# Order of the expert weight loads in a one-layer decoder step with 32 experts

### What does this kernel compute?

```python
def moe_ffn(x, w_router, b_router, w_gate, b_gate, w_up, b_up, w_down, b_down):
    ...
    logits = (xt @ w_router + b_router).astype(jnp.float32)
    top_val, top_idx = lax.top_k(logits, TOP_K)          # TOP_K = 4 of N_EXPERTS = 32
    top_w = jax.nn.softmax(top_val, axis=-1)
    ...
    def expert_block(args):
        tok, e = args
        xb = xt[tok]
        g = xb @ w_gate[e] + b_gate[e]                   # w_gate, w_up, w_down: (32, 1024, 1024) f32
        u = xb @ w_up[e] + b_up[e]
        g = jnp.minimum(g, SWIGLU_LIMIT)
        u = jnp.clip(u, -SWIGLU_LIMIT, SWIGLU_LIMIT)
        return (g * jax.nn.sigmoid(SWIGLU_ALPHA * g) * (u + 1.0)) @ w_down[e] + b_down[e]
    ...
    out = jnp.zeros_like(xt).at[row_tok].add(rows.astype(xt.dtype))

def trunk(x, p, ...):
    ...                                                  # S5 and mLSTM branches, merged
    h = h + (merged @ w_out[i].astype(jnp.float32)).astype(h.dtype)
    h = h + moe_ffn(rmsnorm(h, g_ffn[i]), w_router[i], b_router[i], w_gate[i], ...)
    gate = jax.nn.sigmoid(rmsnorm(h, g_ple[i]) @ w_ple_gate[i])
    h = h + gate * (p[i] @ w_ple_proj[i])
    y = rmsnorm(h, g_final)
```

### What was edited?

The loading loop is turned: one round of it now loads slot 0 for expert p+2 and then slots 2 to 10 for expert p+1, where before a round loaded all six slots for one expert. The first half of gate of expert 1 doesn't use the ring: its 2 MB are loaded early into a new buffer and three buffers that are free by then, and TensorE reads them from there. The first pair is written out of the loops, with the biases of down scattered from four copies of their table. The last pair is written out too, without the gather for a next expert, and its scatter starts behind the first half of the last result. At the end of the kernel the third tile (64 tokens of 1024) is worked on as 128 rows of 512, and a small matmul adds the two halves of its sums of squares; that takes a copy of g_final in the same form. The core of the diff:

```diff
+BIAS = 0
+FIRST, SECOND = 0, 1
...
+        ahead = sb("ahead", [P, D])
...
+        BT_row = BT[:, :].rearrange("p a j q -> p (a j q)")
+        AHEAD = [[ahead[:, 0:512], ahead[:, 512:D]], [BT_row[:, 0:512], BT_row[:, 512:D]],
+                 [zz(D, 512), zz(D + 512, 512)], [rows[:, 0:512], att[:, 0:512]]]
...
+            sp.wait_ge(rows_out, 16)
+            for i, dst in enumerate((ahead[:, :], BT_row, zz(D, D))):
+                sp.dma_start(dst, wexp[0][1, 0, :, i, :]).then_inc(ahead_full, 16)
+            for hf in range(2):
+                sp.dma_start(AHEAD[3][hf], wexp[0][1, 0, :, 3, 512 * hf:512 * hf + 512]).then_inc(ahead_full, 16)
             sp.wait_ge(out_done, 5)
             for s in (8, 10):
                 load_first(s)
-            def load_pass(e, n):
-                for s in range(0, RING, 2):
-                    wait_read(sp, s, n)
-                    sp.dma_start(w4(s), wexp[s // 4][bass.ds(e, 1), s % 4 // 2].rearrange("a p i n -> (a p) i n")).then_inc(slot_full[s], 16)
-
-            with sp.Fori(1, NE) as p:
-                load_pass(p, p)
+
+            def load_slot(s, e, n, beyond=0):
+                wait_read(sp, s, n)
+                sp.dma_start(w4(s), wexp[s // 4][beyond:][bass.ds(e, 1), s % 4 // 2].rearrange("a p i n -> (a p) i n")).then_inc(slot_full[s], 16)
+
+            with sp.Fori(0, NE - 2) as p:
+                load_slot(0, p, p + 1, 2)
+                for s in range(2, RING, 2):
+                    load_slot(s, p, p + 1, 1)
+            for s in range(2, RING, 2):
+                load_slot(s, NE - 1, NE - 1)
             sp.wait_ge(cnt_ready, 1)
             extra = sp.value_load(cnt_i[0:1, 0:1], min_val=0, max_val=EXTRA)
             with sp.If(extra > 0):
                 with sp.Fori(0, extra) as q:
                     e = sp.value_load(cnt_i[0:1, bass.ds(q + 1, 1)], min_val=0, max_val=NE - 1)
-                    load_pass(e, q + NE)
+                    load_slot(0, e, q + (NE - 1))
+                    for s in range(2, RING, 2):
+                        load_slot(s, e, q + NE)
...
-            with act.Fori(MID, NR) as p:
+            with act.Fori(MID, NR - 1) as p:
                 pair_act(p)
             act.wait_ge(cnt_ready, 1)
             extra = act.value_load(cnt_i[0:1, 0:1], min_val=0, max_val=EXTRA)
+            experts_act(NE - 2)
+            gather_act(NE - 1)
+            down_act(NE - 2)
+            y_act(NE - 2, 0)
+            experts_act(NE - 1)
             with act.If(extra > 0):
                 with act.Fori(0, extra) as q:
-                    gather_act(q + (NE + 1))
+                    down_act(q + (NE - 1))
+                    y_act(q + (NE - 1), 1)
+                    gather_act(q + NE)
                     experts_act(q + NE)
-                    down_act(q + NE)
-                    y_act(q + NE, 0)
+            down_act(extra + (NE - 1))
+            y_act(extra + (NE - 1), 1)
...
             def project(n, s0, srcT, dst, done, biased):
                 for k in range(KD):
                     s = s0 + k // 2
-                    if k % 4 == 0:
-                        pe.wait_ge(slot_full[s], n * 16 + 16 * (USED0[s] + 1))
+                    from_ahead = n is SECOND and s0 == 0 and k < 4
+                    if from_ahead and k == 0:
+                        pe.wait_ge(ahead_full, 16 * 5)
+                    elif k % 4 == 0:
+                        loads = USED0[s] + (0 if s == 0 and n is not FIRST else 1)
+                        pe.wait_ge(slot_full[s], n * 16 + 16 * loads)
                     for hf in range(2):
+                        weights = AHEAD[k][hf] if from_ahead else w3(s, 2, D)[:, k % 2, 512 * hf:512 * hf + 512]
                         last = mm_(dst[64 * hf:64 * hf + 64, :], srcT[:, (k % 4) * P + 64 * (k // 4):(k % 4) * P + 64 * (k // 4) + 64],
-                                   w3(s, 2, D)[:, k % 2, 512 * hf:512 * hf + 512], start=not biased and k == 0, stop=k == KD - 1)
-                    if k % 4 == 3:
+                                   weights, start=not biased and k == 0, stop=k == KD - 1)
+                    if k % 4 == 3 and not from_ahead:
                         last.then_inc(pair_free[s // 4] if k < KD - 1 else done, 1)
...
+            def scatter_bias():
+
+                pe.wait_ge(y_ready, 1)
+                pe.wait_ge(pw_ready, 1)
+                pe.wait_ge(acc_add, 2)
+                for m in range(4):
+                    tt, hf, r = m // 2, m % 2, slice(NE * m, NE * m + NE)
+                    mm_(bank[BIAS_BANK[m]][:, :], p_all[r, tt * P:tt * P + P], yb[r, 512 * hf:512 * hf + 512], start=True, stop=True).then_inc(sc_done, 1)
...
-            with pe.Fori(0, MID) as p:
+            pair(BIAS)
+            with pe.Fori(1, MID) as p:
                 pair(p)
             ple_rest()
-            with pe.Fori(MID, NR) as p:
+            with pe.Fori(MID, NR - 1) as p:
                 pair(p)
             pe.wait_ge(cnt_ready, 1)
             extra = pe.value_load(cnt_i[0:1, 0:1], min_val=0, max_val=EXTRA)
-            scatter(NR, 4 * NR + 1)
-            scatter_last(NR)
+
+            def finish(n):
+                hidden_T(n + (NE - 1))
+                weights_T(n + NR)
+                down(n + (NE - 1))
+                scatter(n + NR, n * 2 + (4 * NR + 1), True)
+                scatter_last(n + NR)
+
+            gate_up(NE - 2, NE - 1, NR - 1)
+            gather(NR, 1)
+            hidden_T(NE - 2)
+            gather_T(NE - 1)
+            scatter_last(NR - 1)
+            down(NE - 2)
+            gate_up(NE - 1, NE)
             with pe.If(extra > 0):
                 with pe.Fori(0, extra) as q:
-                    gather(q + (NR + 2), 0)
-                    gather_T(q + (NE + 1))
-                    gate_up(q + NE, q + (NE + 2))
-                    weights_T(q + (NR + 1))
-                    hidden_T(q + NE)
-                    down(q + NE)
-                    scatter(q + (NR + 1), q * 2 + (4 * NR + 3))
-                    scatter_last(q + (NR + 1))
+                    finish(q)
+                    gather(q + (NR + 1), 1)
+                    gather_T(q + NE)
+                    gate_up(q + NE, q + (NE + 1))
+            finish(extra)
...
+            pe.wait_ge(gt_sig, 4)
+            pe.wait_ge(sq_half, 1)
+            mm_(bank[5][:, 0:1], c("pair"), ssq2[:, 0:1], start=True, stop=True).then_inc(pair_done, 1)
```

More of the change, by code:

```diff
@@ L47 @@
 for _name, _n in (("ident", P), ("ones", P), ("triu", P), ("slot", SLOTS), ("tloc", NT), ("amask", 448),
-                  ("seqm", NB), ("seq4", NB // 2), ("gsum", 36), ("half", 2), ("par", 2), ("npar", 2), ("imask", NI), ("start", NT),
+                  ("seqm", NB), ("seq4", NB // 2), ("gsum", 36), ("pair", P), ("half", 2), ("par", 2), ("npar", 2), ("imask", NI), ("start", NT),
                   ("hot", NE + 2), ("pidx", 1), ("halfpi", 1)):
@@ L194, in hybrid_step @@
         gfin = ring[:, 8 * SW:8 * SW + D]
+        gfold = ring[:, 8 * SW + D:8 * SW + D + 512]
         p_tok = zz(5632, TT * 256).rearrange("p (t d) -> p t d", t=TT)
@@ L260, in hybrid_step @@
         rs_ready = sem("rs_ready")
+        ahead_full = sem("ahead_full")
+        half_cleared = sem("half_cleared")
+        pair_done = sem("pair_done")
         wpj_full = sem("wpj_full")
@@ L297, in hybrid_step @@
         BU_BANK = [3, 4, 5, 6]
+        BIAS_BANK = [6, 7, 3, 4, 6]
         def z_bank(n):
@@ L377, in _ @@
             sp.wait_ge(zeroed, 7)
-            sp.dma_start(yb[0:NE, :], t["b_down"][0]).then_inc(bt_full, 16)
+            for m in range(4):
+                sp.dma_start(yb[NE * m:NE * m + NE, :], t["b_down"][0]).then_inc(bt_full, 16)
             sp.wait_ge(z_done, ZT)
@@ L405, in _ @@
                     e = sp.value_load(cnt_i[0:1, bass.ds(q + 1, 1)], min_val=0, max_val=NE - 1)
-                    load_pass(e, q + NE)
+                    load_slot(0, e, q + (NE - 1))
+                    for s in range(2, RING, 2):
+                        load_slot(s, e, q + NE)
             for s in (0, 2):
-                wait_read(sp, s, extra + NE)
+                wait_read(sp, s, extra + (NE - 1 if s == 0 else NE))
                 sp.dma_start(w4(s), t["w_ple_gate"][0, 256 * s:256 * s + 512].rearrange("(p i) n -> p i n", i=4)).then_inc(slot_full[s], 16)
             wait_read(sp, 8, extra + NE)
-            sp.dma_start(gfin, t["g_final"].rearrange("(a n) -> a n", a=1).to_broadcast([P, D])).then_inc(gfin_full, 16)
+            gf = t["g_final"].rearrange("(a n) -> a n", a=1)
+            sp.dma_start(gfin, gf.to_broadcast([P, D])).then_inc(gfin_full, 16)
+            for hf in range(2):
+                sp.dma_start(gfold[64 * hf:64 * hf + 64, :], gf[:, 512 * hf:512 * hf + 512].to_broadcast([64, 512])).then_inc(gfin_full, 16)
             yp = o["yp"][0].rearrange("(t p) d -> t p d", p=P)
-            for n in range(4):
+            for n in range(2):
                 sp.wait_ge(out_ready, n + 1)
[L416 to L420, removed]
```

(118 more changed lines are left out.)

### What does the profiler show before the change?

One profiled execution on the slowest core, in us unless ns is written; L12 is line 12 of the kernel. 1 busy time (PEld: TensorE's weight loads), 2 busy tenths in 40 slices (PEclk: granted clock), 3 DMA queues, 4 the chain that ended last, 5 costly groups with the idle time before them and its releaser, 6 DMA issues.

```text
span 1314.6 us, 14227 instructions
## 1 busy us (share of the span) xinstructions
PE 1279.0 (97%) x5751; PEld 541.5 (41%) x5751; DVE 412.1 (31%) x675; ACT 244.0 (19%) x434; POOL 41.8 (3%) x65
## 2 busy tenths in 40 slices
PE   8999999999999999999999999999999999999986
PEld 6666667755333333333333333333333333333332
DVE  5699944425212222121122212122121212112224
ACT  4456341112010111101011111101001010100123
POOL 3011310010000000000000000000000000000000
PEclk9999999999999999999999999999999999999998
DMA  9343454293899999999999999999999999999931
GB/s 287 121 127 98 123 170 118 67 383 137 312 429 429 429 429 427 429 429 428 429 428 430 427 428 429 427 429 427 428 429 428 429 428 430 427 428 429 428 137 41
DMA packets 62508, 449.83 MB, mean 342 GB/s; under 512 B 5257, under 2 KB 32813, under 8 KB 37649
## 3 DMA queue, kind: packets, MB, share of 16 engines
q1 hardware_dynamic: 60992, 446.59, 82.8%
q0 software_dynamic: 1488, 2.87, 1.0%
HBM read 445.59 MB, written 3.85 MB: 342 GB/s over the span
## 4 chain that ended last, share of the span: by engine, by line
PE 78%; DMA 11%; DVE 7%; ACT 1%; issue 1%; SPq 0%; DVEq 0%; ACTq 0%
PE bank L1669 43%; DMA ring<-in_w_up 11%; PE bank L1343 7%; PE bank L1637 5%; PE bank L1680 5%; PE bank L1451 3%; PE bank L1579 3%; PE bank L1758 2%; PE bank L1694 2%; PE bank L1644 2%; PE bank L1703 1%; PE bank L1685 1%; PE bank L1471 1%; PE bank L1609 1%; DVE ring L945 1%
## 5 line engine op out<-in xcount | busy, mean ns | idle before, releaser
L1669 PE MATMUL bank<-ring,hnT 128*64 128x512 f32 x3072 | 678.7, 595 | 6.9 <-DMA ring<-in_w_up 6.9
L1669 PEld LDWEIGHTS bank<-ring,hnT 128*64 128x64 f32 x3072 | 213.4, 137 | 453.9 <-issue 432.5
L1343 PE MATMUL bank<-hnT,ring 128*128 128x320 f32 x576 | 168.2, 443 | 1.2 <-DVE hnT L821 1.2
L1212 DVE TENSOR_SCALAR zT<-bank 128x512 f32<-128x512 f32 x32 | 22.1, 692 | 426.2 <-PE bank L1669 426.2
L1343 PEld LDWEIGHTS bank<-hnT,ring 128*128 128x128 f32 x576 | 106.4, 192 | 46.6 <-issue 5.6
L1637 PE MATMUL bank<-xkv,zT 128*64 128x512 f32 x396 | 90.6, 592 | 0.6 <-DVE zT L1150 0.6
L1216 DVE TENSOR_SCALAR zT<-bank 128x512 f32<-128x512 f32 x32 | 22.1, 691 | 209.0 <-PE bank L1669 209.0
L743 ACT ACTIVATE att<-bank 64x512 f32<-64x512 f32 x64 | 37.8, 591 | 250.1 <-PE bank L1669 249.3
L709 ACT ACTIVATE hnT<-bank 128x512 f32<-128x512 f32 x33 | 19.7, 597 | 333.2 <-PE bank L1637 333.2
L1228 DVE TENSOR_TENSOR zT<-zT,bank 128x512 f32<-128x512 f32 x85 | 58.5, 688 | 70.7 <-PE bank L1685 44.8
L1680 PE MATMUL bank<-att,zT 128*128 128x512 f32 x136 | 66.1, 618 | 1.3 <-ACT att L743 1.3
(11 more groups left out here) (379 smaller groups left out, 817.4 us busy)
## 6 DMA issues: line engine op xcount, KB each, us to landing
ring<-in_w_up SPq DMA_DIRECT2D x64, 2048.0 KB, 22.0
ring<-in_w_gate SPq DMA_DIRECT2D x64, 2048.0 KB, 21.2
ring<-in_w_down SPq DMA_DIRECT2D x64, 2048.0 KB, 20.1
ring<-in_w_in SPq DMA_DIRECT2D x18, 1024.0 KB, 5.9
ring<-in_w_out SPq DMA_DIRECT2D x4, 1024.0 KB, 10.0
ring<-in_w_ple_gate SPq DMA_DIRECT2D x2, 2048.0 KB, 23.5
ring<-in_w_ssm_up SPq DMA_DIRECT2D x2, 1024.0 KB, 4.9
ring<-in_state_ml_c SPq DMA_DIRECT2D x4, 512.0 KB, 6.0
```

The source lines that it names most:

```text
L1343: last = mm_(bank[z_bank(n)][:, 0:NT], wz[:, k, half * P:half * P + P], hn3[:, k, :], start=k == 0, stop=k == KD - 1)
L1669: last = mm_(dst[64 * hf:64 * hf + 64, :], srcT[:, (k % 4) * P + 64 * (k // 4):(k % 4) * P + 64 * (k // 4) + 64], w3(s, 2, D)[:, k % 2, 51 ...
```

### What were the times without the change?

| what | value |
|---|---|
| time, median of 3 runs | 1312.78 us (1312.44 to 1313.81) |
| the profiled execution: time; span of its profile | 1316.49 us; 1314.6 us |
| TensorE busy | 1279.0 us (97% of the span) |
| VectorE, ScalarE busy | 412.1 us, 244.0 us |
| mean granted TensorE clock | 0.993 |
| read from memory | 445.59 MB |
| longest sum of TensorE's waits for one thing (up weights, L1669) | 6.9 us in 6 waits |

### What was predicted before the run?

TensorE and weight transfers were taken as nearly level, with SyncE's in-order wait for slot 0 now delaying experts 2 to 30: 1312.8 + 427 - 10 = 1730 us, range 1685 to 1785.

### Did it help?

Run time went up by 33.7%.

The changed kernel takes 1755.63 us (median of 4 runs, 1753.11 to 1756.09) against 1313.3 us: 1.3365 times the time before, 95% interval 1.3344 to 1.3386. The forecast was 1730 us, in a range of 1685 to 1785.

The account below looks back on a forecast made before the run.

Parts of the forecast that it names:

- The wait: Experts 2 to 30, loads held until slot 0's release: slot 2 lands 12.5 us after it, slot 6 22.3 us.
- even expert: Loses 12.5 us waiting for the second half of gate, plus 1.7 us for the clock: 14.2 us, 15 times.
- odd one: Expert without a scatter, held by slot 6: 22.3 us less two gate halves of 3.5 us, 15.3 us, 14 times.
- The clock term: After the pause in each even expert, the clock falls to about 0.57 for 4 us, adding 1.7 us.
- The sum: Over the experts, 15 x 14.2 + 14 x 15.3 = 427 us lost; with 10 us saved, 1730 us.
- The savings: Nearly all 6.9 us of up-weight waits, a last gather (2.58 us) and short end steps go: 10 us saved.
- The way to the other side: Slot 0 released an expert earlier than read, stream stays full, only savings left: 1303 us; chance of faster 0.04.

### Why was the prediction right?

**The main cause is the order of the loads in SyncE's queue.** The loading loop asks for slot 0 of the expert after the next before the other slots of the next one. Slot 0 is not free until TensorE has read half of the next expert's gate out of it (this moment is called the release below), and SyncE issues nothing past a wait. So every expert from 2 to 30 is some way into its work when the rest of its weights is asked for: TensorE waits 29 times for gate weights, 370.9 us in all, where it had no such wait before. The prediction read this off the loop and the signal counts, and the runs bear it out from both sides: the kernel before with only this order took 1782.6 us in place of 1313.3, and the changed kernel with slot 0 asked for last in its round took 1307.9 us in place of 1755.6. With slot 2 alone moved ahead of slot 0 it took 1562.7.

The Trainium skill states, in "DMA: Bandwidth & Descriptors", in the section on the anatomy of one DMA, that a semaphore wait happens on the issuing sequencer before dispatch and that the DMA engines only work off their queues; the section describes the path by GpSimd. This trace agrees for SyncE: its longest wait at the load's line was 45.6 us, against 22.9 before, and no load left for 42 us between two rounds.

**The wait was sized well.** The prediction built the landing times from 1 MB loads on quiet queues (4.9 us) and the rate of the stream: slot 2 at 12.5 us and slot 6 at 22.3 us after the release. The trace has 12.7 and 22.7 in the first pair. Asking which of several loads binds each expert was needed too. In an even expert the scatter of the last pair's results stands between gate and up, so up's loads have landed when TensorE comes to them, and the wait for slot 2 (the second half of gate) counts in full. In an odd one slot 6 (the second half of up) is the last to be waited for, and whatever slowed the half before it is hidden.

**The clock term was too small.** The prediction took 1.7 us for each even expert from the 4 us of low clock that followed a shorter pause in the kernel before. Behind the 12.7 us waits the second half of gate takes 5.03 us in the first such expert and 6.57 in the last, against 3.5, so 1.5 to 3.1 us are lost, about 2.9 in most. The granted clock is already at 0.50, the lower of its two levels, when TensorE goes on (394 to 400 us), and by these losses it stays there for an estimated 3 to 6 us of work, at half a microsecond lost in each.

**The sum.** From the release of expert 2 (386.09 us) to that of expert 30 (1632.30) lie 1246.2 us. TensorE's own work there is 14 pairs of 57.03 us and 5.5 us for a projection of the embedding, 803.9 in all; 442.3 are lost, and with some 15.7 for expert 30, 458. The prediction had 427: 15 even experts at 14.2 us and 14 odd ones at 15.3. By the releases in the trace an even one lost 15.6 us on average, most of the difference in the clock term, and an odd one 16.0; that is 21 and 10 us more. The time rose by 442.3 us, 15.7 less than 458, and this rest is what the change saves, where 10 were counted. The two profiled executions show 18.4 us of savings: 3.4 up to the release of expert 2, 9.1 of waits and short delays that the kernel before had between experts 2 and 30, and 5.9 behind them; the profiled execution of the kernel before was itself 3.2 us over the median. Two errors of opposite sign, of 31 and 6 us, leave the 25.6 between 1730 and 1755.6.

**The savings were wrong in their reason.** The prediction held that the early load of 2 MB would take away most of the 6.9 us that TensorE had waited for up weights. In the changed kernel the larger waits swallow these. With slot 0 asked for last in its round, the kernel with the early buffers takes 1307.9 us, and without them, on the loading loop of before, 1308.1: nothing is gained, and 5.9 us of waits for up weights are still there. With the early buffers the loop opens with a slot that is released 3 us later, and the weight loads move about 2 MB less in their first stretch; what was loaded early is lost there. The saving of 5 us that is left, in both, goes with the rewritten passes and the third tile: the tail from the last down matmul to the end takes 52.9 us in place of 57.9. The last gather, 2.58 us, was counted as saved too, but it ran while VectorE and ScalarE made the last hidden values ready, for which TensorE now waits: without it the stretch between up and down of the last expert takes 3.9 us in place of 4.3, and down then 8.15 us in place of 7.04. Whether an order that opens with slot 0 of expert 2 and only from the next round on puts slot 0 last would keep the gain of the early load was not tried.

**The way to the other side,** a release of slot 0 an expert earlier than read, did not happen; its price, 1303 us, would have been near the 1307.9 us that the kernel takes once the loads come in the order of their release.

### What carries over to other kernels?

Write the loads of a ring in the order in which their slots come free, and test each wait in a queue by asking what stands behind it: a prefetch that is waited for in order is a barrier for all that the present step needs. Prefetching one slot further changes which signal frees it, so read off the counts which work must have been done. And when two loops are to be compared, write out the sequence that they issue; moving a load from the head of a round to the tail of the one before changes nothing.

### What was not expected of the hardware?

The delay until the clock comes back is not the same each time: 12.7 us after the release in both, the slowed half of gate took 5.03 us in expert 2 and 6.57 us in expert 30, where the granted clock was still 0.50 between 1645 and 1648 us (the chain of waits, then the window):

```profile
1628.69 3.61 PE bank L1719 x16
...
1644.96 6.57 PE bank L1719 x16
```

```profile
1645.00:1648.00 3.00, 3.00 (x8) 0.96 (x10) 0.00 (x0) 0.00 (x0) 0.00 (x0) 0.50 1.02 437
```

It grows over the first such pauses and then holds: 5.03, 5.63, 5.92, 6.11 and 6.38 us in experts 2 to 10, and 6.35 to 6.57 in all later ones. The kernel that issues the same sequence of loads from a rewritten loop shows the same, 5.07, 5.31, 5.83, 6.23 and 6.42. What sets it, these runs don't tell.
